# Transposed normalised input kept in device memory between the two projections of a block

**Profile.** The page is one execution under the profiler, slowest core; times in us unless marked ns, Lnnn a source line. Parts: engine busy times, 40 slices in busy tenths (PEclk is TensorE's granted clock), DMA queues, the critical chain, the costliest instruction groups (busy, mean ns, idle before and its releaser), DMA issues.

```text
span 4764.0 us, 100306 instructions; the slowest of 8 cores (4731.6 to 4764.0 us)
## 1 busy us (share of the span) xinstructions
PE 3925.5 (82%) x41888; PEld 2361.5 (50%) x41888; DVE 1476.9 (31%) x2986; ACT 3629.7 (76%) x4722; POOL 73.5 (2%) x81
## 2 busy tenths in 40 slices
PE   0788888877888888677898988988989889889897
PEld 0555544544545445454554554545545455455454
DVE  3534243335342442455214014132141131311412
ACT  0477968853869678434796996978969879699697
POOL 3000000000000000000000000000000000000000
PEclk9899989987999999778999999999989999999899
DMA  8521131135121311455101103011030020110200
GB/s 254 174 80 46 54 98 31 51 102 164 46 65 35 98 45 37 120 157 179 50 2 53 47 2 98 2 45 55 2 95 5 19 81 2 45 54 1 81 1 19
DMA packets 123326, 308.91 MB, mean 65 GB/s; under 512 B 12416, under 2 KB 12544, under 8 KB 122880
## 3 DMA queue, kind: packets, MB, share of 16 engines
q1 hardware_dynamic: 109920, 262.13, 18.7%
q0 software_dynamic: 9216, 33.56, 1.9%
q10 hardware_dynamic: 3744, 6.82, 0.4%
HBM read 262.09 MB, written 40.37 MB: 63 GB/s over the span
## 4 chain that ended last, share of the span: by engine, by line
ACT 62%; PE 24%; DVE 7%; issue 4%; DMA 2%; POOL 0%; DVEq 0%; ACTq 0%; SPq 0%; POOLq 0%
ACT E L577 58%; PE ps L366 8%; PE ps L371 6%; PE ps L455 5%; ACT hbf L485 2%; PE ps L345 1%; DVE hT L678 1%; DMA wsc<-wbf 1%; DVE t_b L702 1%; DVE hbf L670 1%; PE ps L397 1%; PE ps L419 1%; DVE t_a L706 1%; DVE qT L710 1%; PE ps L327 1%
## 5 line engine op out<-in xcount | busy, mean ns | idle before, releaser
L577 ACT ACTIVATE E<-ps 128x1024 bf16<-128x1024 f32 x3072 | 2827.9, 1236 | 19.1 <-PE ps L400 18.9
L397 PE MATMUL ps<-qT,kaT 64*128 64x512 bf16 x3072 | 1200.1, 391 | 180.2 <-ACT E L577 58.2
L400 PE MATMUL ps<-qT,kbT 64*128 64x512 bf16 x3072 | 1200.2, 392 | 112.9
L419 PE MATMUL ps<-VB,E 128*128 128x129 bf16 x12288 | 1244.7, 225 | 7.5 <-ACT E L577 6.3
L419 PEld LDWEIGHTS ps<-VB,E 128*128 128x128 bf16 x12288 | 707.1, 98 | 714.8 <-issue 679.2
L425 PE MATMUL ps<-VA,E 128*128 128x65 bf16 x12288 | 882.2, 194 | 0.0
L769 DVE RECIPROCAL rcp<-ps 128x4 f32<-128x4 f32 x128 | 23.3, 182 | 2305.6 <-PE ps L425 2305.6
L425 PEld LDWEIGHTS ps<-VA,E 128*128 128x128 bf16 x12288 | 670.9, 98 | 0.0
L371 PE MATMUL ps<-hT,wbf 128*128 128x512 bf16 x1664 | 469.0, 437 | 57.6 <-DVE hT L678 51.4
L397 PEld LDWEIGHTS ps<-qT,kaT 64*128 64x128 bf16 x3072 | 283.2, 92 | 368.6 <-ACT E L577 327.8
L345 PE MATMUL ps<-cmat_bf,hbf 128*128 128x128 bf16 x1024 | 124.4, 297 | 388.7 <-DVE hbf L670 388.7
(11 more groups left out here) (70 smaller groups left out, 2358.9 us busy)
## 6 DMA issues: line engine op xcount, KB each, us to landing
wbf<-wsc SPq DMA_DIRECT2D x416, 256.0 KB, 2.8
xbuf<-xs SPq DMA_DIRECT2D x192, 512.0 KB, 4.9
ropeb<-rope SPq DMA_DIRECT2D x32, 1024.0 KB, 8.3
ys<-xbuf POOLq DMA_DIRECT2D x64, 512.0 KB, 5.9
xbuf<-wch SPq DMA_DIRECT2D x26, 512.0 KB, 7.4
wsc<-wbf ACTq DMA_DIRECT2D x26, 256.0 KB, 8.1
xbuf<-wout SPq DMA_DIRECT2D x8, 512.0 KB, 6.7
gfin_sb<-gfin SPq DMA_DIRECT2D x1, 512.0 KB, 5.6
```

The source lines that it names most:

```text
L397: ins = e.matmul(bk(bb), lhsT=kaT[p0:p0 + 64, ks], rhs=qT[p0:p0 + 64, i, :], start=True, stop=True)
L400: ins = e.matmul(bk(bb), lhsT=kbT[p0:p0 + 64, i, ks], rhs=qT[p0:p0 + 64, 4 + i, :], start=True, stop=True)
L419: ins = e.matmul(ps[:, cB:cB + 129], lhsT=E[:, uB * 512 + tt * 128:uB * 512 + (tt + 1) * 128], rhs=VB[:, kb, i, 0:129], start=first and tt ...
L577: e.activation(out=Eb[it % NE][:], in_=bk(b0, 2), func=AF.Exp, scale=0.125)._wait_ge(pe_qk, it + 1).then_inc(a_exp, 1)
```

**Timings so far.**

| what | us |
|---|---|
| time, median of 2 runs (4830.87 to 4883.25) | 4857.06 |
| the profiled execution's own time | 4765.56 |
| its span, core 5, the slowest (cores: 4731.6 to 4764.0) | 4764.0 |
| PE (TensorE matmul) busy in the span | 3925.5 (82%) |
| ACT (ScalarE) busy | 3629.7 (76%) |
| DVE (VectorE) busy | 1476.9 (31%) |

**Reference program.**

```python
h = rmsnorm(x, g_norm)
qa, ka, va, ga, qb, kb, vb, gb = split(h @ w_in)      # 3328 columns
oa = softmax(rope2d(rms(qa)) @ rope2d(rms(ka)).T / 8) @ va * silu(ga)       # 8 heads, 2 kv heads
A1, A2 = softmax(rope(qb) @ rope(kb).T / 8)           # two maps for each of 4 heads
ob = rmsnorm((A1 - lam * A2) @ vb) * (1 - lam_init) * silu(gb)
y = rmsnorm(x + concat(oa, ob) @ w_out, g_final)
```

**Change tried.** The "kv" phase makes hT as before and stores it to a device-memory tensor, 1 MB for each block. The "q" phase no longer reads the input, normalises or transposes; SyncE loads hT from that tensor once the chunks before have been projected and the stores have landed.

```diff
+    hsc = nc.dram_tensor("hsc", [TOK // QB, 128, 8, QB], BF16, kind="Internal").ap()
...
-        if ph[0] == "att":
+        if ph[0] in ("att", "q"):            # list of input tiles to load
             continue
... SyncE, before ropeb and the weight chunks of the phase
+                blk = (ph[1] + t0) // QB
+                if ph[0] == "q":
+                    e.wait_ge(pe_proj, n)
+                    e.wait_ge(h_st, 16 * hs)
+                    e.dma_start(out=hT[:], in_=hsc[blk]).then_inc(h_ld, 16)
+                    hl += 1
...
-                    if j == 3:
+                    if j == 3 and ph[0] == "kv":
                         load_x_group()
+                        hs += 1
+                        e.wait_ge(d_hT, 4 * hs)
+                        e.dma_start(out=hsc[blk], in_=hT[:]).then_inc(h_st, 16)
... TensorE
-                for tt in range(4):
+                if ph[0] == "q":
+                    hl += 1
+                    e.wait_ge(h_ld, 16 * hl)
+                for tt in range(4 if ph[0] == "kv" else 0):
                     b0 = 2 * (tt % 2)
... ScalarE
-                for tt in range(4):
+                for tt in range(4 if ph[0] == "kv" else 0):
                     norm_stats(tt)
... VectorE
-                scale(0)
-                scale(1)
-                evac_h(0, tb0)
...
+                if ph[0] == "kv":
+                    if hs:
+                        e.wait_ge(h_st, 16 * hs)
+                    scale(0)
+                    scale(1)
+                    evac_h(0, tb0)
...
+                    hs += 1
```

More of the change, by code:

```diff
@@ L190, in build_program @@
     y_st = [sem("y_st%d" % i) for i in range(NXB)]
+    h_st, h_ld = sem("h_st"), sem("h_ld")
     cm_ld, vec_ld, lam_ld, gf_ld, rope_ld = (sem(n) for n in ("cm_ld", "vec_ld", "lam_ld", "gf_ld", "rope_ld"))
@@ L255, in load_x_group @@
             x_next += 4
-        n = rp = 0
+        n = rp = hs = hl = 0
         first = True
@@ L311, in _ @@
     def _(e):
-        n = t = a = r = it = pr = mt = o = 0
+        hl = n = t = a = r = it = pr = mt = o = 0
         def rotate(m):
@@ L661, in _ @@
         e.wait_ge(gf_ld, 16)
-        xi = t = n = a = r = g = it = pr = sub = o = st_ = mt = rl = 0
+        hs = xi = t = n = a = r = g = it = pr = sub = o = st_ = mt = rl = 0
         def scale(tt):
@@ L721, in _ @@
                     e.wait_ge(pe_proj, n)
-                scale(0)
-                scale(1)
-                evac_h(0, tb0)
[L725 to L729, removed]
+                if ph[0] == "kv":
[4 more added lines that the diff above has]
+                    evac_h(0, tb0)
+                    scale(2)
+                    evac_h(1, tb0 + 1)
+                    scale(3)
+                    evac_h(2, tb0 + 2)
+                    evac_h(3, tb0 + 3)
+                    hs += 1
                 e.wait_ge(rope_ld, 16 * (n_rope + 1))
```

**Effect.** Change in run time: -3.8%.

| | us |
|---|---|
| before, median of 10 runs (4747.9 to 4883.25) | 4761.7 |
| after, median of 11 runs (4574.55 to 4721.6) | 4643.86 |
| after / before, 95% interval | 0.9624 [0.9597, 0.9651] |
| profiled execution after: its own time / its span, core 3 | 4624.8 / 4623.3 |

The kernel became faster by 3.8%.

A forecast was written before the change was run, and what follows sets the result against it. ScalarE was taken to bind attention, with nothing overlapping between attention and the next projections. Terms 177 + 13 + 6 - 8 = 188 us, 3.9%, off 4857 us; predicted 4665 us, range 4575 to 4735.

The forecast's parts named there:

- The step that carries the sum: Between attention and the next projections: preparing hT is all on the path; TensorE starts 13.6 us earlier in 13 phases, 177 us.
- The load of hT is hidden behind attention: In the attention before each "q" phase: the load is issued early into an almost idle queue (2 GB/s), so it is hidden.
- A pause of 2 us may leave the granted clock high: First sixteen projection matmuls after attention: a shorter pause may keep TensorE's clock high, about 1 us each, 13 us in all.
- The three "q" phases behind "kv" gain 2 us each: "q" phases directly after "kv": the 1 MB load starts only at the projections' end, so they gain 2 us each, 6 us.
- The stores cost 8 us: In the 16 "kv" phases: stores of hT go ahead of weight chunks in the queue, about 0.5 us each, 8 us.
- The way to end slower: less clock in attention: In attention: without pauses the chip grants less clock; at 0.8, +370 us, about 5040 us in all; chance of slower 0.03.

**Why the prediction was right, and where two of its terms were not.**

**The cause.** The kernel became faster because in 13 blocks the stretch between attention's last matmul and the first query projection, in which TensorE had nothing to do but 32 transposes, is no longer 16.03 us long, but 3.03. Summed, that is 209.6 us before and 39.5 after, 170 us, of spans that differ by 167. The measured ratio was 0.9624 [0.9597, 0.9651]; the forecast, 4665 us from 4857, meant 0.9605. That 4665 also lies close to the measured median of 4643.86 us is in part luck: it was reckoned from two runs of before, at 4857 us, which lay 95 us above the later median of 4761.7. The ratio is the fair comparison.

**The step that carries the sum: between attention and the projections nothing overlaps, the norm, the scaling, the transposes and the copies lie on the path, and all of that goes.** Right. 13.6 us for each of 13 phases, 177 us, were forecast; 13.00 us and 170 were measured. The difference is the hand-over from VectorE's last read to TensorE: the forecast let TensorE start at 608.2, 0.1 us after that read's end, where after the change the read ended at 599.56 and the first matmul came at 600.24, 0.68 us later.

**The load of hT is hidden behind attention.** Right. With the stores and loads left out, the 13 pauses summed to 38.0 us, against 39.5. With the load held back until attention's last matmul, they summed to 70.4 us, 5.4 us each, and the kernel became 0.7% slower than the changed one, 34 us. No work had been put back in that run, so the time followed the pauses and not the amount of work; and the 13 "q" phases themselves took as long as before (476.3 us, and 477.2).

**A pause of 2 us may leave the granted clock high, 13 us in all.** Wrong; this term was zero. The 13 "q" phases took 477.2 us before and 476.3 after. The pause was 3.03 us, the granted clock (the share of TensorE's full clock that it is given) was 0.68 on the mean of the pause and 0.50 behind it, TensorE's 1.2 GHz level, and the first sixteen matmuls of the phase shown took 6.00 us, no less than before. With twelve matmuls put into the pause the clock stayed at 1.00, the sixteen took 3.61 us and the phases 449.4 us. The two levels are those that the Trainium skill, "TensorE: Matmul & The Clock Gate", section "Part 1: The HAM clock gate (the "warmup" mystery)", gives for an idle and a busy TensorE; the trace agrees, 0.50 after the pause and 1.00 in attention.

**The three "q" phases behind "kv" gain 2 us each, 6 in all.** Wrong, it was nothing: their pauses were 36.3 us in sum before, 40.5 and 33.3 in two executions after. The forecast saw that table and weights queue behind hT but gave too little for it. Before the change these loads were issued 3.7 us earlier against the end of the "kv" projections (3.2 us ahead of it for the table, now 0.5 us behind it); the new wait for the last projection stands ahead of them in the same queue, and TensorE then waited for a weight chunk (13.63 us on core 5). With those loads put ahead of hT the sum was 25.7 us, against 33.3 for the changed kernel on the same chip. With the three phases left as they had been, the kernel's time could not be told from the changed kernel's.

**The stores cost 8 us.** About right: the "kv" phases took 348.9 and 352.0 us after, 343.1 without stores and loads, so 6 to 9 us; the forecast gave no row for its 0.5 us a phase. Part of it is in the first block of the program, where TensorE waited 3.18 us for a weight chunk on core 5 (1.06 before): that block took 24.0 to 26.7 us on four cores after and 20.8 to 22.5 without the traffic, about 4 of the 6 us, but only about 3 of the 9 in a second execution.

**The way to end slower: less clock in attention.** It did not come: a window of attention was granted 1.00 before and after, and attention took 2892.6 us before and 2886.6 and 2888.6 after (the forecast had reckoned with some 2,815). Why it is 4 to 6 us less was not tried; the kernels of the other runs had 2890 to 2892, and the cores of the one execution of before lie 8 us apart, so it may be chance.

Sum: 170 for the pauses, nothing for the clock and the first phases, 6 to 9 less for the stores, 4 to 6 more in attention: 165 to 170 us, where 188 were forecast and the spans differ by 167. The forecast was thus too high by its two terms that came to nothing, 19 us, and by the hand-over, 7 us. By the ratio the slowest core gained 179 us of 4755; these rows, of one execution of each kernel, do not account for the 12 us between.

**What to carry to other kernels.**

Work that repeats at a seam where nothing overlaps costs its whole length, however small its share of busy time; keeping its result in device memory pays when the reload can be issued a stage earlier, and then only the remaining hand-over counts. Where the same reload has no stage to hide behind, it only takes the place of the work. And a new wait in an in-order load queue holds back every load behind it: look at what used to be issued there early, here the table and the weights.

**What the runs showed of the hardware.**

- An idle TensorE loses its clock sooner than I had expected: behind a pause of 3.03 us the granted clock was 0.50 for about 5 us of work, and it fell at each of the 13 pauses of that core, all 2.92 to 3.06 us long. At the place shown sixteen 128x512 matmuls took 6.00 us; with the pause filled with matmuls they took 3.61. At 13 places this was worth 25 us, 0.5% of the kernel.
- 1 MB was the same load in both places: the pause that waited for it was 5.41 us with the queues quiet, and 8.34 us behind "kv", with weights in flight beside it. Whether the weights are the reason was not tried.
